# Two pairs of experts written out ahead of the loop over the pairs

**Trace summary.** One profiled execution on the slowest core, in us unless ns is written; L12 is line 12 of the kernel. 1 busy time (PEld: TensorE's weight loads), 2 busy tenths in 40 slices (PEclk: granted clock), 3 DMA queues, 4 the chain that ended last, 5 costly groups with the idle time before them and its releaser, 6 DMA issues.

```text
span 1427.3 us, 17679 instructions
## 1 busy us (share of the span) xinstructions
PE 1370.8 (96%) x6724; PEld 1122.0 (79%) x6724; DVE 1143.4 (80%) x794; ACT 1001.2 (70%) x745; POOL 78.0 (5%) x72
## 2 busy tenths in 40 slices
PE   9999999999999999999998999998999999989996
PEld 7997788888899887877776778777777777767785
DVE  5886444454678688999987999987899997989997
ACT  6465443433546668888887897886887878978885
POOL 1011000000000010011000003000004000300000
PEclk9999999999999989999999999999999999999999
DMA  9637555554463359999999999999999999999993
GB/s 348 223 105 260 167 189 193 186 196 149 152 201 134 118 177 363 391 411 415 400 408 348 397 398 413 410 404 381 340 400 413 408 405 397 401 413 414 404 402 152
DMA packets 129523, 445.51 MB, mean 312 GB/s; under 512 B 9696, under 2 KB 13984, under 8 KB 114992
## 3 DMA queue, kind: packets, MB, share of 16 engines
q1 hardware_dynamic: 124912, 433.92, 80.0%
q0 software_dynamic: 2592, 7.45, 1.5%
q10 hardware_dynamic: 1952, 3.18, 0.6%
HBM read 437.70 MB, written 6.82 MB: 311 GB/s over the span
## 4 chain that ended last, share of the span: by engine, by line
PE 67%; DVE 11%; issue 9%; DMA 7%; ACT 5%; ACTq 0%; SPq 0%; DVEq 0%
PE ps L1568 18%; PE ps L1570 18%; PE ps L1569 18%; DVE w_lo L1391 8%; DMA raw<-in_moe_w_gate_dram 3%; DMA raw<-in_moe_w_down_dram 2%; ACT w_hi L760 2%; PE ps L1832 2%; DMA raw<-in_moe_w_up_dram 1%; PE ps L1834 1%; PE ps L1854 1%; PE ps L1860 1%; DVE w_lo L998 1%; PE ps L1916 1%; PE ps L1845 1%
## 5 line engine op out<-in xcount | busy, mean ns | idle before, releaser
L1391 DVE TENSOR_TENSOR w_lo<-raw,w_hi 128x2048 fp32r<-128x2048 f32 x333 | 749.4, 2287 | 81.4 <-ACT w_hi L760 78.9
L760 ACT ACTIVATE w_hi<-raw 128x2048 fp32r<-128x2048 f32 x332 | 630.5, 1917 | 139.7 <-PE ps L1570 72.2
L998 DVE TENSOR_TENSOR w_lo<-raw,w_hi 128x2048 fp32r<-128x2048 f32 (+2 forms) x81 | 176.8, 2186 | 98.7 <-ACT w_hi L578 98.4
L578 ACT ACTIVATE w_hi<-raw 128x2048 fp32r<-128x2048 f32 (+2 forms) x81 | 148.2, 1831 | 102.6 <-PE ps L1570 101.5
L1832 PE MATMUL ps<-w_hi,aG 128*128 128x512 f32 x448 | 186.0, 415 | 22.2 <-DVE w_lo L1391 11.2
L1834 PE MATMUL ps<-w_lo,aG 128*128 128x512 f32 x448 | 179.2, 400 | 0.0
L1568 PE MATMUL ps<-w_hi,aG 128*128 128x512 f32 x448 | 175.7, 392 | 0.0
L1570 PE MATMUL ps<-w_hi,aG 128*128 128x512 f32 x448 | 175.2, 391 | 0.0
L1569 PE MATMUL ps<-w_lo,aG 128*128 128x512 f32 x448 | 175.1, 391 | 0.0
L1568 PE MATMUL ps<-w_hi,aT_hi 128*128 128x512 f32 (+2 forms) x432 | 161.0, 373 | 4.4 <-DVE aT_lo L1017 2.6
L1570 PE MATMUL ps<-w_hi,aT_lo 128*128 128x512 f32 (+2 forms) x432 | 158.2, 366 | 0.0
(11 more groups left out here) (341 smaller groups left out, 1759.8 us busy)
## 6 DMA issues: line engine op xcount, KB each, us to landing
raw<-in_moe_w_gate_dram SPq DMA_DIRECT2D x112, 1024.0 KB, 8.7
raw<-in_moe_w_up_dram SPq DMA_DIRECT2D x112, 1024.0 KB, 8.9
raw<-in_moe_w_down_dram SPq DMA_DIRECT2D x112, 1024.0 KB, 8.8
raw<-in_w_in_dram SPq DMA_DIRECT2D x20, 1024.0 KB, 7.4
raw<-in_ffn_w_gate_dram SPq DMA_DIRECT2D x14, 1024.0 KB, 5.1
raw<-in_ffn_w_up_dram SPq DMA_DIRECT2D x14, 1024.0 KB, 5.1
raw<-in_ffn_w_down_dram SPq DMA_DIRECT2D x14, 1024.0 KB, 4.9
raw<-in_w_out_dram SPq DMA_DIRECT2D x8, 1024.0 KB, 5.0
```

Source lines behind the costliest of these rows:

```text
L578: nc.scalar.activation(w_hi[:, slot % SPL, 0:n], raw[:, slot, 0:n], ACT.Copy).then_inc(hi_ready, 1)
L760: nc.scalar.activation(moe_hi(pos), raw[:, slot, :], ACT.Copy).then_inc(hi_ready, 1)
L998: V.tensor_tensor(w_lo[:, slot % SPL, 0:n], raw[:, slot, 0:n], w_hi[:, slot % SPL, 0:n].bitcast(F32), ALU.subtract).then_inc(lo_ready[slot ...
L1391: V.tensor_tensor(moe_lo(pos), raw[:, pos % 6, :], moe_hi(pos).bitcast(F32), ALU.subtract)\
```

**Timings so far.**

- time, median of 3 runs (lowest to highest): 1430.85 us (1428.78 to 1431.71)
- the profiled execution: time, span: 1429.12 us, 1427.3 us
- PE busy: 1370.8 us (96%)
- VectorE busy: 1143.4 us (80%)
- ScalarE busy: 1001.2 us (70%)
- HBM read, mean over the span: 437.70 MB, 311 GB/s (with the writes)
- loads of expert weights: 3 x 112 of 1024 KB
- queue of kind instruction (q8): 50 packets, 0.82 MB
- chain that ended last, by engine: PE 67%, DVE 11%, issue 9%, DMA 7%, ACT 5%

**Task.**

```python
def moe_swiglu(h, router_w, wg, wu, wd):
    logits = jnp.einsum('bsd,de->bse', h, router_w).astype(jnp.float32)
    top_val, top_idx = lax.top_k(logits, TOP_K)
    gates = jax.nn.softmax(top_val, axis=-1)
    combine = jnp.sum(jax.nn.one_hot(top_idx, N_EXPERTS, dtype=jnp.float32) * gates[..., None], axis=-2)
    out = jnp.zeros_like(h)
    for e in range(N_EXPERTS):
        out = out + combine[..., e:e + 1].astype(h.dtype) * swiglu(h, wg[e], wu[e], wd[e])
    return out
```

**Modification.** On each of the five engines the calls for the pairs 0 and 1 stand ahead of the loop, with `p` a Python number; the loop begins at 2. `last` is at least 3, so both are always there. GpSimd's body gets a name so that it can be called. With `p` a number, VectorE's `select` takes its column with a fixed index.

```diff
--- before.py
+++ after.py
@@ -81,6 +81,7 @@
 
 PAIR = 2 * 6 * FC
 HALF = 64
+AHEAD = 2
 A_COL, B_COL = (0, P + 2 * HALF), (P, P + HALF)
 ASLOTS = 8
 SLOTS = 2 * ASLOTS
@@ -448,7 +449,9 @@
             moe_gate_up(0, 0, 0, R0)
             sp.wait_ge(experts_listed, 1)
             last = sp.value_load(last_pair[0:1, 0:1], min_val=3, max_val=ASLOTS - 1)
-            with sp.Fori(0, last) as p:
+            for p in range(AHEAD):
+                moe_pair(p, True)
+            with sp.Fori(AHEAD, last) as p:
                 moe_pair(p, True)
             moe_pair(last, False)
             for b in range(NB):
@@ -512,13 +515,19 @@
             ins.then_inc(sel_built, 1)
             pool.wait_ge(routed, 1)
             last = pool.value_load(last_pair[0:1, 0:1], min_val=3, max_val=ASLOTS - 1)
-            with pool.Fori(0, last) as p:
+            def built(p):
+
                 pool.wait_ge(cur_ready, p + 2)
                 nc.gpsimd.tensor_tensor(small[:, 0, 8:9], cur[:, 0, 0:1], cur[:, 0, 0:1], ALU.mult)
                 for b in range(NB):
                     nc.gpsimd.tensor_scalar(sel[:, b, HALF:HALF + P], iota, cur[:, b, 0:1], None, ALU.is_equal)
                     ins = build_b(b)
                 ins.then_inc(sel_built, 1)
+
+            for p in range(AHEAD):
+                built(p)
+            with pool.Fori(AHEAD, last) as p:
+                built(p)
             for b in range(NB):
                 for h in range(2):
                     ins = nc.gpsimd.tensor_scalar(selB[:, b, h * HALF:(h + 1) * HALF], iota[:, 0:HALF], cur[:, b, 1:2],
@@ -907,7 +916,9 @@
                 act.wait_ge(row_zeroed, 16 * ZERO_DMAS)
                 act.wait_ge(routed, 1)
                 last = act.value_load(last_pair[0:1, 0:1], min_val=3, max_val=ASLOTS - 1)
-                with act.Fori(0, last) as p:
+                for p in range(AHEAD):
+                    pair(p, True)
+                with act.Fori(AHEAD, last) as p:
                     pair(p, True)
                 pair(last, False)
                 norm(4, [x_added] * NB, (1, 2))
@@ -1446,7 +1457,7 @@
                     evac_sT(i + 1, u0)
                     if more and i == 2:
                         dve.wait_ge(sel_built, p + 1)
-                        select(p + 1, True)
+                        select(p + 1, not isinstance(p, int))
                     if not more:
                         add_rows(i - 1)
                 lo(71, 74)
@@ -1495,7 +1506,9 @@
                 gate_times_up(0, 0, g0)
                 moe_split(g0 + 11, 11)
                 evac_sT(0, 0)
-                with dve.Fori(0, last) as p:
+                for p in range(AHEAD):
+                    pair(p, True)
+                with dve.Fori(AHEAD, last) as p:
                     pair(p, True)
                 pair(last, False)
                 dve.wait_ge(x_added, 2)
@@ -2073,7 +2086,9 @@
                 last = pe.value_load(last_pair[0:1, 0:1], min_val=3, max_val=ASLOTS - 1)
                 pe.wait_ge(gath2_done, 2)
                 pe.wait_ge(foldm_ready, 1)
-                with pe.Fori(0, last) as p:
+                for p in range(AHEAD):
+                    pair(p, True)
+                with pe.Fori(AHEAD, last) as p:
                     pair(p, True)
                 pair(last, False)
```

**After the run.** New time over old: 0.9916, so faster.

The changed kernel took 1418.76 us (median of five runs, 1415.39 to 1420.98), the kernel before 1431.71 us beside it (1428.78 to 1435.01). The ratio is 0.9916, with a 95% interval of 0.9903 to 0.9930: faster by 0.84%, about 12 us. The profiled execution had a span of 1413.6 us, against 1427.3 us before.

What follows compares the result with a forecast made beforehand. In the expert stage TensorE and the weight stream, about 410 GB/s, were taken to run close to their limits. Two jumps at about 5.3 us give 1430.85 - 10.6, about 1420 us; range 1413 to 1426 us for 8 in 10.

Steps and rivals of the forecast that it cites:

- the gaps of 4.68 and 5.17 us were the jump: Expert stage, first and second pair's ends: TensorE's unexplained idle time is the loop's jump back; without jumps, no gap.
- the longer code might stall: Rival, slower 0.04: code fetched beside the full stream, stalls at loop seams; two more at 5.3 us give about 1441 us.
- 5.3 us for a jump, 10.6 us in all: Pairs beginning with a jump take 225.9 and 226.0 us, the first 220.6; two jumps removed save 10.6 us.
- the stream would give it back: Weight stream, nearly full at about 410 GB/s, dips to 348, 381 and 340 at the jumps; must regain that transfer.
- 10 us from the dips: Lost weight transfer in the slices at the jumps, measured against 410 GB/s: about 10 us to be regained.
- fixed numbers in waits and addresses would bring nothing: On the engines, waits and addresses with fixed numbers save a little, but nothing that the weight stream lets through.

**Why the prediction was right, and where its sum was off.**

**The main cause** of the 12 us is that TensorE no longer jumps back to the start of its loop's body between the pairs, and so no longer waits for code. With TensorE's first two pairs alone written out, and the four other engines looping as before, the kernel took 1417.73 us, ratio 0.9893 (0.9875 to 0.9912); with the other four written out and TensorE looping it took 1433.46 us, ratio 1.0009 (0.9999 to 1.0018). The whole change measured 0.9916 (0.9903 to 0.9930).

**That the gaps of 4.68 and 5.17 us were the jump, and would vanish.** Right. They stood behind the last transposes of the first and second pair, with no releaser named; the third end, where the loop is left, had none. After the change the first matmul follows the transposes' start by 0.86 us at all three ends (763.59 - 762.73, 982.35 - 981.49, 1201.05 - 1200.18, all within 0.01 us), also where the written-out code runs into the loop.

**What the jump waits for.** The forecast itself did not say; only its rival, that the longer code might stall, spoke of code to be fetched. The runs show it. The trace before has one packet on the instruction queue q8 within each gap, as the view of the DMA queues shows for 765.1 to 765.8 us (queue, kind: packets, MB, share of 16 engines):

```profile
q1 hardware_dynamic: 65, 0.26, 90.9%
q8 instruction: 1, 0.02, 9.3%
```

That queue brings TensorE's code: with TensorE's pairs alone written out it had 47 packets instead of 50, with the other engines' alone 50. In windows of 0.2 us the packet starts in 765.2 to 765.4, about 3 us after the transposes began (762.28 us) and 2.7 to 2.9 us ahead of the next matmul (768.07 us). At the second jump it starts in 991.6 to 991.8, 2.6 to 2.8 us ahead of the matmul at 994.43 us. Moving the start of the loop's code close to a block's end, with nothing else changed, added a second gap at each jump and made the kernel slower, 1438.77 us (1.0051, 1.0036 to 1.0066). With a hint that the branch would be taken, one of two gaps fell to 2.04 us: its packet started 0.3 to 0.5 us after the transposes' start, and the first matmul followed it by 2.7 to 2.9 us as ever. So the gap ends about 2.7 us after the packet starts, early or late, which work at the loop's end would not explain.

The shorter loop of the dense stage shows no such wait. It has 152 matmuls in its body (48 each for gate, up and down, 8 transposes) against 946 in a pair, and over 165 to 360 us, which takes in its jumps back, the view of TensorE's waits lists none at all and q8 has one packet. Where between the two lengths the waits begin, no run here shows.

**The size, 5.3 us for a jump, 10.6 us in all.** Too small; this is the step that was mis-sized. The prediction subtracted the first pair's 220.6 us from 225.9 and 226.0 (226.15 when both ends are read in one view) as if the first were a pair without a jump like any other. It is not the right measure: it takes 220.9 us after the change too, while the second and third then take 218.8 and 218.7. So a jump cost 7.1 and 7.5 us, 14.6 in all. The first pair has a start of its own: over 540 to 560 us before, the granted clock was 0.91 and the stream 347 GB/s. What was overlooked beside it is the clock. After each gap TensorE was granted half its clock, 0.50, for 7 and 12 matmuls, and they started 0.43 us apart instead of 0.23: 1.4 us at the first jump. At the second, from the transposes' start to the thirteenth matmul, it was 11.56 us before (999.71 - 988.15) and 3.70 us after (985.19 - 981.49), 7.9 us less, of which 5.4 came up to the first matmul and 2.4 in the slow ones. The timeline before has the two ends of that stretch:

```profile
994.43 0.79 PE L1832 MATMUL ps<-w_hi,aG 128*128 128x512 f32 x1 [5.17 <-issue]
...
999.71 0.41 PE L1832 MATMUL ps<-w_hi,aG 128*128 128x512 f32 x1
```

Gaps and slow matmuls sum to 14.2 us, nearly all of it. The time still fell inside the range, 1.2 us below the point: the pairs gave 4 us more than the sum and the rest of the span 0.9 us less (13.7 of 14.6), the median of the runs moved by 13 us, or 12 by the ratio, and the kernel before took 1431.71 us beside it where the forecast started from 1430.85. That the point came so near is in part luck.

**That the stream would give it back.** Right: with the gaps gone, the two pairs drew 407 GB/s instead of 394 to 395, and the lowest slices at the seams rose from 348 and 340 to 387 and 390. The stream lost this to TensorE's stall, not to its own engines' jumps: with TensorE's pairs alone written out it moved 396 and 394 GB/s over 760 to 800 and 980 to 1020 us, with the other engines' alone 348 and 344. So the dips and the gaps are one loss seen twice. The prediction's 10 us from the dips was low like the other sum; both pointed the same way, but their agreement did not make the size right.

**That fixed numbers in waits and addresses would bring nothing.** Right: the second pair, written out with fixed numbers, took 218.76 us and the third, in the loop with registers, 218.69 us, and the first pair did not shorten. The little that they were to save on the engines was an estimate, and it is hardly to be seen: over the first pair VectorE was busy 198.74 us against 198.78 before, ScalarE 184.58 against 184.71.

**That the longer code might stall at the seams into and out of the loop.** It did not happen in this kernel: no gap stands at either seam, and the page shows 47 packets on the instruction queue q8 instead of 50; the other instruction queue, q14, went from 17 to 27 without a cost to be seen. TensorE's straight code arrived in time while the weights moved at 407 GB/s: just behind the first seam a q8 packet starts in 765.8 to 766.0 us, and no matmul waits. But a price that depends on where the code happens to lie was closer than the prediction knew. With one pair written out instead of two, the loop began, by where its second gap stands, eight matmuls before a block's end: a gap of 4.56 us was followed by one of 2.69 us, and the kernel took 1428.39 us, ratio 0.9980 (0.9968 to 0.9993), a gain of 3 us where half of 12 was expected. With the same loop moved to the start of a block it took 1423.59 us, 0.9945 (0.9926 to 0.9965).

**What to carry to other kernels.**

Where an engine stands still at the end of a long loop's body with no releaser named, and not where the loop is left, look at the instruction queue in that stretch: with a packet in it, the gap may be code on its way, and writing out passes (here those of TensorE alone were enough) removes it. Count what the stall does afterwards too, here 1.4 and 2.4 us at half clock, and take as the yardstick a pass that is alike in everything but the jump. When a jump must stay, where the loop's start lies in its block of code counts too: here about 3 us each time round (10.8 against 7.6 us).

**What the runs showed of the hardware that was not expected.**

- One jump of the same loop cost between 7 and 11 us depending on the position of its code: 7.1 and 7.5 us as it lay, 10.8 us (229.5 - 218.7) with eight matmuls left in the block of its target, 7.6 us (226.3 - 218.7) at a block's start.
- With the loop's start eight matmuls ahead of a block's end a second gap follows (2.69, 1.73 and 2.14 us): the block behind a jump's target is not there yet when the first is used up. Its packet started between 0.0 and 1.0 us after the eighth matmul did.
- In all ten first gaps of the kernel before and the runs that kept a jump, the first matmul came 2.5 to 2.9 us after the packet on q8 started; the gaps, of 2.04 to 5.33 us, differ by when the packet started.
- Behind the first gap of each jump, 4.42 to 5.33 us long, the matmuls ran at 0.63 us for a while, where the rows before grant 0.50 of the clock; behind the one gap of 2.04 us they took 0.40 us at once.
- Announcing the branch helped at one jump and not at the other in the same execution (2.04 and 4.67 us); the cause of that was not tried.
